# Two pieces of VectorE work move one step later in the heads' loop of the layers with pools

## The edit

In the loop of VectorE, `early_sums` goes from step 4 to step 5, behind the scores of heads 4 and 5 and the copy of head 2, and `early_norms` from step 5 to step 6, behind the copy of head 3.

```diff
-                    if i == 4 and kind == HYB:
+                    if i == 5 and kind == HYB:
                         asked_early = early_sums(l)
-                    if i == 5 and kind == HYB:
+                    if i == 6 and kind == HYB:
                         early_norms(early_gain, asked_early)
```

## The program it belongs to

```python
def rms_normalise(y):
    yf = y.astype(jnp.float32)
    return yf * lax.rsqrt(jnp.mean(yf * yf, axis=-1, keepdims=True) + RMS_EPS)

def hybrid_mixer(x, w_in, pool_w, pool_scale, rel_bias, g_mix, w_out):
    h = x @ w_in
    ...
    y_pool = pool_mixer(u_pool, pool_w, pool_scale)          # 256 columns
    y_chunk = chunk_attention(qc, kc, vc, rel_bias)          # 6 heads of 64, softmax
    y_sb = stick_breaking_attention(qs, ks, vs)              # 6 heads of 64
    y = jnp.concatenate([rms_normalise(y_pool), rms_normalise(y_chunk), rms_normalise(y_sb)], axis=-1)
    y = (y * g_mix.astype(jnp.float32)).astype(x.dtype)
    return y @ w_out
```

## The kernel as it stood

| | |
|---|---|
| median of 3 executions | 2467.28 us (2465.87 to 2469.51) |
| the profiled execution's own time | 2468.71 us |
| its span in the trace | 2466.9 us |
| mean granted clock of TensorE | 0.998 |
| TensorE busy | 2421.7 us, 98% of the span |
| VectorE busy | 1732.9 us, 70% |
| ScalarE busy | 1446.9 us, 59% |
| GpSimd busy | 80.9 us, 3% |

### One profiled run, no edit

How to read it: one execution, slowest core, us unless ns; L and a number is a source line. 1 busy time by engine, 2 the same in 40 slices (tenths; PEclk the granted TensorE clock), 3 DMA queues, 4 the chain that set the end, 5 groups by cost and what they waited for, 6 DMA issues and landing times. The chain is left out here.

```text
span 2466.9 us, 32262 instructions
## 1 busy us (share of the span) xinstructions
PE 2421.7 (98%) x12697; PEld 2037.8 (83%) x12697; DVE 1732.9 (70%) x1926; ACT 1446.9 (59%) x1655; POOL 80.9 (3%) x98
## 2 busy tenths in 40 slices
PE   9999999999999999999999999999999999999998
PEld 7889978788888888888778888888888788888887
DVE  5565466888898898888985765666656665557654
ACT  6344454588888888888755554454444544456442
POOL 1000010000000000000000200000000000002000
PEclk9999999999999999999999999999999999999999
DMA  9256552699999999999965265452655165552553
GB/s 318 64 204 205 187 193 71 225 350 352 348 341 348 337 349 351 337 349 340 350 232 205 88 208 193 154 198 91 223 188 196 55 210 188 186 195 91 195 188 102
DMA packets 242222, 555.41 MB, mean 225 GB/s; under 512 B 10824, under 2 KB 36832, under 8 KB 241760
## 3 DMA queue, kind: packets, MB, share of 16 engines
q1 hardware_dynamic: 242016, 552.41, 64.7%
HBM read 551.31 MB, written 1.07 MB: 224 GB/s over the span
## 5 line engine op out<-in xcount | busy, mean ns | idle before, releaser
L1923 DVE TENSOR_TENSOR wlo<-raw,whi 128x2048 fp32r<-128x2048 f32 x486 | 1112.4, 2297 | 454.8 <-ACT whi L1525 454.1
L1525 ACT ACTIVATE whi<-raw 128x2048 fp32r<-128x2048 f32 x488 | 935.2, 1924 | 566.2 <-PE bank L889 139.3
L811 PE MATMUL bank<-whi,xt 128*128 128x512 f32 (+1 forms) x1056 | 311.5, 379 | 3.2 <-DVE xt L1940 1.5
L1148 PE MATMUL bank<-whi,xt 128*128 128x512 f32 (+1 forms) x768 | 222.6, 374 | 3.8 <-DVE wlo L1923 2.9
L811 PEld LDWEIGHTS bank<-whi,xt 128*128 128x128 f32 x1056 | 189.6, 188 | 42.6 <-issue 5.1
L991 PE MATMUL bank<-xt,whi 128*128 128x512 f32 x768 | 209.1, 394 | 0.0
L811 PE MATMUL bank<-wlo,xt 128*128 128x512 f32 (+1 forms) x528 | 197.6, 374 | 0.0
L889 PE MATMUL bank<-whi,h_hi 128*128 128x512 f32 x600 | 186.1, 391 | 0.0
L889 PE MATMUL bank<-whi,h_lo 128*128 128x512 f32 x600 | 185.1, 390 | 0.0
L889 PE MATMUL bank<-wlo,h_hi 128*128 128x512 f32 x600 | 185.1, 390 | 0.0
L1148 PEld LDWEIGHTS bank<-whi,xt 128*128 128x128 f32 x768 | 137.9, 189 | 29.3 <-issue 4.9
(11 more groups left out here) (303 smaller groups left out, 3805.4 us busy)
## 6 DMA issues: line engine op xcount, KB each, us to landing
raw<-in_moe_wg SPq DMA_DIRECT2D x88, 1024.0 KB, 6.2
raw<-in_moe_wu SPq DMA_DIRECT2D x88, 1024.0 KB, 5.9
raw<-in_moe_wd SPq DMA_DIRECT2D x88, 1024.0 KB, 5.9
raw<-in_mlp_w_up SPq DMA_DIRECT2D x64, 1024.0 KB, 5.3
raw<-in_mlp_w_down SPq DMA_DIRECT2D x64, 1024.0 KB, 4.9
raw<-in_diff_w_in SPq DMA_DIRECT2D x24, 1024.0 KB, 5.2
raw<-in_w_in SPq DMA_DIRECT2D x19, 1024.0 KB, 7.5
raw<-in_moba_w_in SPq DMA_DIRECT2D x12, 1024.0 KB, 5.1
```

The costliest lines, as they stand in the source:

```text
L811: mm = pe.matmul(proj_bank(l, c, t)[:, 0:width], a[:, kx, t * P:(t + 1) * P], b[:, k, :], start=(kx == 0 and i == 0), stop=(kx == KT - 1 a ...
L1148: mm = pe.matmul(bank[b][:, 0:width], a[:, kx, t * P:(t + 1) * P], w[:, k, :], start=(kx == 0 and i == 0), stop=(kx == KT - 1 and i == 2))
L1525: act.activation(whi[u % NH][:, :], raw[u % NR][:, :], ACT.Copy).then_inc(hi_ready[u % NR], 2)
L1923: dve.tensor_tensor(wlo[u % NR][:, :], raw[u % NR][:, :], whi[u % NH][:, :].bitcast(F32), ALU.subtract).then_inc(lo_ready[u % NR], 2)
```

## On the chip

Run time stayed within half a per cent, up by 0.24%.

| | before | after |
|---|---|---|
| median, each of 15 executions | 2467.31 us | 2473.80 us |
| lowest to highest | 2465.87 to 2471.69 us | 2471.76 to 2478.57 us |
| the profiled execution's own time | 2468.71 us | 2471.76 us |
| its span in the trace | 2466.9 us | 2470.0 us |
| TensorE busy | 2421.7 us | 2421.3 us |

The kernel after takes 1.0024 times as long (95% interval 1.0017 to 1.0031), which is 5.9 us (the two medians differ by 6.5 us). TensorE and VectorE work as long as before, so what came in is waiting. The profile after shows the fastest of the 15 executions, and that of before an execution 1.4 us over the median, so the two spans differ by 3.1 us only.

What follows compares the result with a forecast made beforehand. The prediction took TensorE, busy 98% of the span, to set the time. Stops of some 1.85 us in each of two layers made 3.7 us, hence 2471.0 us, with a range of 2468.7 to 2474.0 us.

Steps and rivals of the forecast that it cites:

- The sums cost nothing where they were: VectorE, 409.01 to about 410.94: sums hidden while scores of heads 4 and 5 are written; removing them gives back almost nothing.
- The copy of head 3 stays in time: VectorE: sums take the scaling's old slot, 412.55 to about 414.5, so the fourth head's copy stays near 414.4.
- the root and then the scaling come into the open: GpSimd's root ends at about 415.5 instead of being hidden; VectorE's scaling behind it, 1.93 us, ends at about 417.5.
- TensorE waits 1.8 us at the turn: TensorE reaches the turn of the scaled parts at 415.72 and stands still for 1.8 us until the scaling ends.
- A stop of TensorE lasts to the end: In the two layers with pools, a TensorE stop delays the kernel's end unless a later wait swallows it.
- the rival: Expert stage's 6.0 us wait swallows layer 1's delay, layer 0's slow stretch falls into its stop: 2468.2 us; no separate chance.
- Some 3.7 us in all, 2471.0 us: Whole kernel: some 1.85 us lost in each of two layers, 3.7 us together, giving 2471.0 us.
- a stretch at the lower clock: Layer 0's slow transposes (1.90 us instead of 1.04) might be hidden, or layer 1 gain such a stretch: about 1 us either way.
- Within 0.2% as the likeliest: Whole kernel's time against before: within 0.2% chance 0.70, slower by over 0.2% 0.27, faster by over 0.2% 0.03.

## Looking back

### Why the prediction was right, and what it sized too small

The main cause: the sums left a hole in VectorE's time that cost nothing and went behind it, so that sums, root and scaling now follow one another up to the turn of the scaled parts, and TensorE stands still there for 1.74 us in each of two layers. That is 3.5 us of the 6 us. With the sums alone moved the kernel took 2478.3 us; with the scaling alone moved it took 2467.8 us, beside 2468.2 us before.

- *The sums cost nothing where they were.* Right. With them gone, VectorE waits 1.77 us for the scores of heads 4 and 5.
- *The copy of head 3 stays in time; the root and then the scaling come into the open; TensorE waits 1.8 us at the turn.* Right. TensorE's wait for the copy is 0.75 us as before, VectorE waits 0.68 us for the root, and TensorE's new wait is 1.74 us in both layers, 3.5 us in all.
- *A stop of TensorE lasts to the end; the rival was that the expert stage swallows layer 1's.* Right, and the rival is refuted: the kernel after came out of layer 1's mixer 4.4 us late and out of that stage 4.6 us late, and TensorE's waits for low parts of weights there went from 6.0 to 6.3 us.
- *Some 3.7 us in all, 2471.0 us.* This is the step that was mis-sized. It is the right price of the stops, but the loss is about 6 us (2473.8 us; ratio 1.0024, 1.0017 to 1.0031), inside the range, but only 0.2 us under its upper end. That it held was in part luck, since the missing 2.5 us nearly fill the 3.0 us between the forecast and that end. The prediction held a stretch at the lower clock possible, "for about 1 us either way", and kept it out of the sum as if it might as well help. It did not help. In the trace of the kernel after, layer 1, which ran at full clock before, has such a stretch: the eight transposes behind the stop took 1.97 us instead of 1.04, and the way from the turn to the output projection was 1.25 us longer. Over the executions whose clock is on record the mean granted clock fell from 0.9986 to 0.9969. With 7 added matmuls that keep TensorE busy during the stop it was back at 0.9988, and the kernel took 2471.8 us, beside 2473.6 us for the change on the same chip and 2467.6 us before; on another chip the same filled kernel took 2473.3 us, beside 2468.2 us before.
- *Within 0.2% as the likeliest.* With that term too small this was too sure: the measured ratio lies just over 0.2%, its interval on both sides of it.

The Trainium skill ("TensorE: Matmul & The Clock Gate", part 1, "The HAM clock gate") states that the throttled state is the default and that activity releases it. The kernel with the stop filled agrees, with a mean clock of 0.9988 against 0.9969. A stop alone does not settle it in each execution: in a second trace of the kernel after, layer 1 had the same stop of 1.74 us and kept the full clock, and the way from the turn to the output projection took 3.27 us, beside 4.46 us in the first trace.

What stays open: with the change in layer 0 alone the kernel took 2473.2 us, more than the half that the stop of 1.74 us makes likely, and its only trace is of one of its faster executions. The share of the clock in the 6 us is not measured closely. What the stops leave over is 2.5 us, and a fit over the executions gives 2.6 us (0.001 of mean clock goes with 1.5 us). The filled kernel gave back 1.8 us, with an interval that overlaps that of the change; but the added matmuls cost something too: where the clock was low before they began, they took 3.18 us instead of 1.87 and held up the turn by 1.40 us.

### What to carry to other kernels

Before a small piece of work is moved back on an engine, look at what the engine does in its old place: in a hole that a wait makes anyway it can be free, as it was here, and so can what hangs on it on other engines. Follow the chain that it starts (here sums, root on another engine, scaling, transposes) to the instruction of the bottleneck engine that consumes it, and compare the two times of arrival. And a stop of TensorE can cost more than its own length, because the clock can fall with it (here some 2.5 us beside 3.5 us of stops); count that term as a cost, not as noise that may go either way. Work that only fills the stop did not get all of that term back, and in one trace, where the clock was low already, it made the stop longer.

### What the runs showed of the hardware

Two stops of 1.7 us in some 2470 us were enough to change the mean clock of the executions from 0.9986 to 0.9969. Over the kernels of this case the mean clock goes down as TensorE's new waits grow:

| what was moved | longest wait at head 3's copy or at the turn, in how many layers | mean clock |
|---|---|---|
| nothing | 0.75 us, two | 0.9986 |
| the scaling alone | 0.93 us, two | 0.9989 |
| sums and scaling, layer 0 alone | 1.74 us, one | 0.9975 |
| sums and scaling | 1.74 us, two | 0.9969 |
| the sums alone | 3.83 us, two | 0.9962 |

The low clock is not in the same place each time. In one execution after the change the clock was low in both layers (0.87 over 13 us in each). In another of the same kernel it was low for longer in layer 0, and full in layer 1:

```profile
99.00:115.00 16.00, 13.33 (x63) 11.36 (x64) 10.32 (x30) 3.80 (x8) 1.73 (x2) 0.79 0.00 1
415.00:428.00 13.00, 9.85 (x67) 8.47 (x66) 11.05 (x36) 4.85 (x12) 1.72 (x2) 1.00 0.01 1
```

In that second execution layer 1 has the same stop, at full clock:

```profile
421.17 1.09 PE L766 MATMUL bank<-cst,y 128*128 128x128 f32 x8 [1.74 <-DVE y L2369]
...
424.44 1.20 PE L889 MATMUL bank<-whi,xt 128*128 128x512 f32 x4 [0.31 <-DVE xt L1947]
```

From the turn to the output projection that is the 3.27 us named above. Nor does the low clock need a new stop: in the kernel before it fell in layer 0 at about 101.5 us, behind a wait of 0.75 us.

So one trace of each kernel can hide or double such a term. Here the profiles alone would have given 3.1 us for a loss of about 6.
